# At most four weight chunks in the DMA queue from chunk 8 on

**Profiler page.** How to read it: one execution, slowest core, us unless ns; L and a number is a source line. 1 busy time by engine, 2 the same in 40 slices (tenths; PEclk the granted TensorE clock), 3 DMA queues, 4 the chain that set the end, 5 groups by cost and what they waited for, 6 DMA issues and landing times.

```text
span 275.9 us, 4479 instructions; the slowest of 8 cores (271.8 to 275.9 us)
## 1 busy us (share of the span) xinstructions
PE 263.4 (95%) x1803; PEld 212.0 (77%) x1803; DVE 143.6 (52%) x240; ACT 127.5 (46%) x224; POOL 2.9 (1%) x11
## 2 busy tenths in 40 slices
PE   8699999999999999999999999999999999999683
PEld 8599999999999999999999985755533334566342
DVE  0698999988989898965555361553301010000002
ACT  2797777776767666774444163443203102000021
POOL 0000000000000000000000030000000000000000
PEclk9999999999999999999999999999999999999999
DMA  5999999999999999999999999999999999999951
GB/s 110 352 312 352 331 339 332 284 321 338 343 332 310 324 325 336 330 345 332 314 327 324 339 336 348 312 308 334 339 293 323 331 323 338 352 333 309 313 175 41
DMA packets 25411, 85.93 MB, mean 312 GB/s; under 512 B 2992, under 2 KB 3888, under 8 KB 25392
## 3 DMA queue, kind: packets, MB, share of 16 engines
q1 hardware_dynamic: 25392, 85.66, 95.3%
HBM read 85.39 MB, written 0.26 MB: 310 GB/s over the span
## 4 chain that ended last, share of the span: by engine, by line
PE 81%; DMA 10%; DVE 4%; ACT 2%; SPq 1%; issue 0%; DVEq 0%; ACTq 0%
PE bank L769 34%; PE bank L842 28%; PE bank L771 15%; DMA raw<-in_weights 10%; DVE lo L563 2%; PE bank L776 1%; ACT hi L379 1%; PE bank L945 1%; PE bank L921 0%; DVE gate_up L590 0%; DVE gate_up L595 0%; PE bank L964 0%; PE bank L959 0%; PE bank L954 0%; DVE x_sq L581 0%
## 5 line engine op out<-in xcount | busy, mean ns | idle before, releaser
L769 PE MATMUL bank<-h,hi 128*128 128x384 f32 x352 | 99.8, 360 | 1.9 <-ACT hi L397 1.4
L563 DVE TENSOR_TENSOR lo<-raw,hi 128x1024 fp32r<-128x1024 f32 x66 | 80.1, 1221 | 14.9 <-ACT hi L379 14.7
L771 PE MATMUL bank<-h,lo 128*128 128x192 f32 x352 | 85.1, 252 | 0.0
L379 ACT ACTIVATE hi<-raw 128x1024 fp32r<-128x1024 f32 x65 | 68.0, 1052 | 16.5 <-PE bank L771 15.8
L842 PE MATMUL bank<-raw,h_f 128*64 128x512 f32 (+5 forms) x352 | 65.7, 480 | 2.8 <-DMA raw<-in_weights 2.7
L769 PEld LDWEIGHTS bank<-h,hi 128*128 128x128 f32 x352 | 65.9, 188 | 2.5 <-ACT hi L397 1.6
L771 PEld LDWEIGHTS bank<-h,lo 128*128 128x128 f32 x352 | 65.6, 191 | 0.0
L842 PEld LDWEIGHTS bank<-raw,h_f 128*64 128x64 f32 (+1 forms) x352 | 27.6, 142 | 33.7 <-issue 27.6
L769 PE MATMUL bank<-act,hi 128*128 128x384 f32 x176 | 50.1, 359 | 0.0
L771 PE MATMUL bank<-act,lo 128*128 128x192 f32 x176 | 44.1, 250 | 0.0
L771 PEld LDWEIGHTS bank<-act,lo 128*128 128x128 f32 x176 | 33.6, 191 | 0.0
(11 more groups left out here) (133 smaller groups left out, 152.5 us busy)
## 6 DMA issues: line engine op xcount, KB each, us to landing
raw<-in_weights SPq DMA_DIRECT2D x147, 512.0 KB, 18.3
raw<-in_narrow SPq DMA_DIRECT2D x16, 384.0 KB, 15.5
x_t<-in_x SPq DMA_DIRECT2D x2, 384.0 KB, 6.7
raw<-in_weights SPq DMA_DIRECT2D x2, 256.0 KB, 7.2
pool_w<-in_pool_w SPq DMA_DIRECT2D x1, 256.0 KB, 15.8
bands<-in_bands SPq DMA_DIRECT2D x1, 128.0 KB, 16.2
ident_fold<-in_ident SPq DMA_DIRECT2D x1, 128.0 KB, 15.8
out<-x_nat SPq DMA_DIRECT2D x2, 64.0 KB, 2.0
```

The source lines that it names most:

```text
L379: nc.scalar.activation(hi_slot(c)[:], raw[SLOT[c]][:], ACT.Copy).then_inc(w_hi_act, 1)
L563: nc.vector.tensor_tensor(lo[SLOT[c]][:], raw[SLOT[c]][:], f32(hi_slot(c)[:]), ALU.subtract)\
L769: ins = nc.tensor.matmul(dst[:, 0:2 * TOK], w[0], x.rearrange("p a t -> p (a t)"), start=first, stop=False)
L771: ins = nc.tensor.matmul(dst[:, 0:TOK], w[1], x[:, 0, :], start=False, stop=last)
```

**Starting point.**

- time, median of 3 runs: 277.17 us (276.98 to 294.98)
- the profiled execution, its time: 277.63 us
- its span on the slowest core: 275.9 us (cores: 271.8 to 275.9)
- busy share of the span: PE, VectorE, ScalarE: 95%, 52%, 46%
- read from HBM per core: 85.39 MB, 310 GB/s over the span
- granted clock of TensorE, all cores: 0.996 to 1.000 of full speed

**Reference program.**

```python
h = rms_norm(x, ffn1_norm)
x = x + 0.5 * ((silu(h @ w_gate1) * (h @ w_up1)) @ w_down1)      # 1024 -> 2816 -> 1024
z = rms_norm(x, mix_norm) @ w_in                                  # pool 512 | q 512 | k 128 | v 128
pool_y = causal_pool_mixer(z[:, :512], pool_w, pool_scale)
attn_y = sliding_window_sink_attention(q, k, v, attn_sinks)       # window 128
x = x + concat(rms_norm(pool_y), rms_norm(attn_y)) @ w_out
h = rms_norm(x, ffn2_norm)
x = x + 0.5 * ((silu(h @ w_gate2) * (h @ w_up2)) @ w_down2)
x = x + sigmoid(rms_norm(x, ple_norm) @ w_ple_gate) * (p @ w_ple_proj)
```

**Modification.** From chunk 8 on, before it issues the DMA of chunk c, SyncE also waits on the landing semaphore of chunk c - 4.

```diff
 CHUNKS = C_PLE + KD
+
+PACED_FROM, IN_FLIGHT = 8, 4
...
         def _(sp):
             def load(c):
 
+                if c >= PACED_FROM:
+                    sp.wait_ge(*raw_ready(c - IN_FLIGHT))
                 if LOAD_WHEN_USED[c]:
                     sp.wait_ge(w_used, LOAD_WHEN_USED[c])
```

**Estimate beforehand.** TensorE limits the first two thirds and the weight stream through SyncE's queue sets the end. From 277.2 us, 2.5 us of gain less about 1 us for pauses gives 277.2 - 1.5 = 275.7 us, range 271.5 to 282.

**Effect.** Run time went up by 3.5%.

The changed kernel takes 286.78 us (median of 4 runs, 285.19 to 288.67) against 277.36 us before (median of 4). One of the four before ran in a slower state, at 294.98 us; without it the median is 277.17 us, and the ratio to that is 1.0347, 95% interval 1.0306 to 1.0389. The changed kernel is slower by 9.6 us. The profiled execution took 287.07 us, its slowest core 285.3 us, the cores 277.5 to 285.3 us.

What follows compares the result with a forecast made beforehand.

Steps and rivals of the forecast that it cites:

- The engines stay fed on average: DMA queue during the weight stream: with three chunks still queued, 4.8 us, against 2.0 us per landing, engines should stay fed.
- 4.8 us of queued work: SyncE's queue: the three chunks still queued when the chunk four ahead of the next one has landed.
- pauses: Weight stream: times when fast DMA engines wait for a whole chunk to land, counted as a loss of about 1 us.
- the tail: After 264 us, one DMA engine lags: evening out saves at most 4.5 us, counted as 2.5 us of gain.
- the strongest way to a slower time: Weight stream: engines drift beyond the slack, fast ones run dry on many chunks, 3% lost, near 285 us; all slower by over 2%: 0.19.
- the 2.8 us of slack: DMA queue: 4.8 us still queued less the 2.0 us a small store takes to land; drift beyond it starves fast engines.

**Why the prediction was wrong.**

The main cause of the 9.6 us: with no more than four chunks in the queue, each new one waiting for a whole landing, the weight stream slows down, and the stream sets the end of this kernel. On the mean of the cores it fell from 328 to 315 GB/s from 25 to 250 us. With the wait set three, four, five, six and eight chunks back the time against the kernel before was 1.182, 1.035, 0.998, 0.996 and 0.998, always measured on the same chip as the kernel before. So the depth of the paced queue is the cause. How a short queue slows the stream is shown only in part.

*The engines stay fed on average.* The prediction set 4.8 us of queued work against the 2.0 us in which a small store lands, let the stream keep its pace of 1.59 us a chunk, and counted about 1 us for pauses. This is the step that failed. The average holds: the first engine to finish a chunk still had 3.1 us left at the next issue in the middle case. The pace did not hold. Over the eight cores the middle engine of the last chunk finishes at 274.1 us instead of 265.2, a loss of 8.9 us in place of 1. With it, and with the smaller gain in the tail below, the prediction's sum gives 277.2 - 1.6 + 8.9 = 284.5 us, above the range's end of 282.

Engines that ran nearly dry do not explain it alone. 7.1% of the chunks were issued while the first engine had under 2 us left. The wide (512 KB) ones among them, 5.5 on each core without the one that follows the small constants, took the middle engine 2.09 us instead of 1.59: 2.7 us. The stretch of narrow (384 KB) chunks, of which 35 of 128 on the eight cores were issued so, took 2.0 us more. The largest part, 4.4 us, lies on the other wide chunks: about 132 on each core, at 1.62 us instead of 1.59. Only with the wait three chunks back did the nearly dry issues rule: 60 of the wide chunks on each core, at 2.21 us.

*A whole landing is the landing of the slowest engine.* The prediction named a drift of more than 2.8 us as the strongest way to a slower time, put it near 285 us, and gave all slower times 0.19. The time came out near that, at 286.78 us, but in part by luck: it had fast engines run dry on many chunks, while only 7.1% were issued with under 2 us left, and about half of the lost time lies on the others. The landing records of the kernel before already held the drift: from the first engine to the last one a chunk took 4.4 us to land in the middle case, more than the 2.8 us of slack. The prediction had read the drift only in the tail, as something to gain. The Trainium skill, in DMA: Bandwidth & Descriptors, section "Why a DMA increments its semaphore by 16 and not by 1", says that a DMA's engines finish independently and that only the full 16 means that all data has landed. By that rule the slowest engine rules every wait, and the trace agrees with its 4.4 us.

*The tail is evened out.* The prediction counted 2.5 us of gain from engines that end together. The mechanism was right, the size too large: from the middle engine's landing of the last chunk to the last engine's it was 3.1 us before and 1.5 us after, averaged over the cores, so 1.6 us. The sum closes: 8.9 - 1.6 = 7.3 us later for the last landing (275.6 against 268.3 us), and 7.2 us on the mean span of the cores (281.1 against 273.9). On the slowest core it is more, because the cores now end further apart, 277.5 to 285.3 us instead of 271.8 to 275.9.

*The wait itself costs nothing.* The prediction put no price on it, and this held. Set six chunks back it held SyncE for 158 us in 131 waits, nearly the 177 us in 133 waits of the changed kernel, and the time fell by 0.4%. In that run the weights ended by 266 us instead of 270, but TensorE had work until 268 us, so that most of the gain of an even tail could not come through.

What stays open is why the packets take longer. On the mean of the cores 15.83 packets were under way instead of 16.01, which is 1.1% less work in flight, and the mean 4 KB packet took 0.202 us instead of 0.197, 2.6% more. Together they nearly make up the loss in rate, and the packets are the larger part. They are longer away from the nearly dry issues too: 2.2% of the packets there took over 0.7 us (2.8% around these issues), against 1.1% in the kernel before. Placing the rows of a chunk 592 KB apart in DRAM instead of 4 KB did not remove the cost: pacing four chunks deep still took 2.85% there (290.80 against 282.74 us). Nor is it settled whether the small number of chunks or the tie to the slowest engine does the harm. A wait on only a part of a chunk's 16 landings, which would keep the queue short without the tie to the slowest engine, was not tried.

**What to carry to other kernels.**

The mean round trip is not enough to size a window on landings. Against the 2.0 us of a small store four chunks (6.4 us of work) looked safe and lost 3.5%; five lost nothing. The warning in the trace of the kernel before was the spread of the engines' landings, 4.4 us for one chunk; that the spread is what sets the depth needed is not shown. The narrow chunks suffered most at the same depth (254 GB/s against 311), which speaks for counting the window in bytes; that was not tried. And before paying for an earlier end of the weights, look at how much work the tensor engine has left at that point.

**What the hardware showed that was not expected.**

A DMA share near 1.00 is no proof of a full stream. In the changed kernel it read 0.97 to 1.00 from 25 to 250 us while the rate fell from about 328 to between 299 and 321 GB/s on the slowest core. The share adds up the time of the packets, and the packets themselves took longer: those of over 0.7 us doubled, from 1.1% to 2.3%, while the median stayed at 0.159 us. Only with three chunks did the share fall (0.89 to 0.93).

The edge is sharp: between five and three chunks in flight the time goes from no loss to 18%. The five were measured on a chip whose granted clock was near 0.95, where TensorE had more weight in the time; there the stream kept 325 to 332 GB/s.

The Trainium skill gives, in HBM Reference, section "Specifications (TRN2)", about 358 GB/s for each core when both cores of a pair stream. The 327 to 329 GB/s of the kernel before lie under it, and so do the 328 to 332 GB/s with the wait set six chunks back.

TensorE's clock fell in the starved tail: in the changed kernel TensorE was busy 0.12 us of the 2 us from 270 us on, and the granted clock was then 0.65 and 0.50 of full speed (0.50 is the level of 1.2 GHz) for the next two stretches of 2 us, with the last weights arriving. It cost next to nothing at the end: the last weights landed at 279.15 us and the last matmul ended 1.16 us later, in the kernel before 1.17 us later.
